# Both attention stages of a prefill-and-decode layer joined into one stage on TensorE, with the expert gate computed by a sigmoid

## Chip, cores and metric

One core of one Trainium2 chip. The time is in microseconds of device time for one execution of the whole program, the slowest core's; here there is only one. Engines: PE is TensorE, DVE is VectorE, ACT is ScalarE, POOL is GpSimd, SP is the engine that issues most DMAs.

## What is computed

One transformer layer for a prompt of 1040 tokens (16 meta tokens and 1024) and 32 sample tokens with a cache of 2048 each, all in float32: a norm and a projection, two kinds of attention side by side, an output projection, and a layer of 32 experts of which each token uses two. What the change touches is the prompt's attention and the experts' gate:

```python
# stick-breaking heads: 8 of width 64
z = q.k / 8 ;  visible = k_pos < q_pos
log_keep = where(visible, -softplus(z), 0)
between  = reverse_cumsum(log_keep) - log_keep
w = where(visible, exp(log_sigmoid(z) + between), 0) ;  out = w @ v
# differential heads: 4 pairs of width 64, values 128 wide
p = softmax(where(k_chunk <= q_chunk, q.k / 8, -inf)) ;  a = p[0] - lam * p[1] ;  out = a @ v
# expert
h = silu(x @ w_gate) * (x @ w_up) ;  y = h @ w_down
```

## The kernel before, in words

The program is a sequence of blocks, each with one instruction stream per engine, written out by hand in its order, and semaphores between them; a barrier ends each block. `project` (L187) makes queries and keys transposed in SBUF and stores keys and values. `attend_sb` (L592) and then `attend_df` (L825) do the attention of the 1024 first prompt tokens. `stacked` (L1081) does the last 16 prompt tokens and the samples, `mix_out` the output projection, `route` the choice of experts, `experts` (L2084) the products, `combine` the end.

Both attention stages go over 32 jobs (i, r): i is the block of 128 queries (0 to 7), r one of four pairs of heads. A job of block i has i+1 tiles of 128 keys; the differential one has 16 keys more, since a chunk of 64 tokens sees itself. Float32 products run as two passes on PE.

*Stick-breaking.* PE makes the scores of both heads from 64-row products in chunks of up to 512 keys, adds the mask by a bf16 product with the identity (L688, L692; two buffers `psZ` of two banks), ScalarE writes sigmoid(-z) into `E` (L766), VectorE runs one scan over both heads (L798) which gives the products of the keeps, PE transposes them in groups of two key tiles (L705, three banks `psT`), ScalarE copies them out (L775), PE multiplies them with the differences of neighbouring value rows `dv` (L722, 128 x 64 products, one per head, side by side), and VectorE keeps the result (L804). GpSimd forms `dv` (L675). In step k PE interleaves the transposes and values of job k with the scores of job k+2, group by group.

*Differential.* PE makes the scores (L906, three buffers of 1024 keys; the 16 keys above 1024 go through `psTd`, L924), VectorE takes each row's maximum from PSUM (L1051), ScalarE the exponential with its sum (L1008), VectorE reciprocal, factor and mix of the two maps (L1064 to L1067), PE transposes the mix in groups of four tiles through one bank `psTd` (L936), ScalarE copies it out (L988, the 16-key tile by L992), PE multiplies with the values (L950, full 128 x 128, the last tile 16 rows), and ScalarE keeps the result (L1016).

*Experts.* For each tile of 128 rows PE computes `psG` = rows x (gate, up) (L2205). ScalarE copies it to SBUF (L2255, which frees `psG`) and takes exp(-gate) (L2257); VectorE adds one, takes the reciprocal and multiplies twice (L2296 to L2302). PE transposes that (L2193) in the midst of the next tile's L2205, and does the down product (L2218).

Other rows shown below belong to other parts: L2186 is the transpose of the experts' input rows on PE. L1467 copies score chunks out of PSUM with the sign turned while it keeps the running minimum, in `stacked`; L1374 is the exponential there, with the table load before it. L1933 is a memset on GpSimd, L2375 a power on GpSimd in `combine`.

## Time and profile before

| | us |
|---|---|
| median of 3 runs | 1426.29 (1421.44 to 1430.97) |
| the profiled execution | 1429.9 |
| its span, first to last instruction | 1427.8 |
| mean granted TensorE clock | 0.899 |
| first stick-breaking transpose | 374.0 |
| last stick-breaking result kept (L804) | 516.5 |
| last differential result kept (L1016) | 702.4 |

The profile is of one execution. Its times are microseconds from the first instruction; "busy" counts an engine's instructions and not its waits. The granted clock is the share of full speed (2.4 GHz) that PE was given: 1.00, or 0.50 which is 1.2 GHz. In a window row the engine's numbers stand in the order PE, weight loads of PE, DVE, ACT, POOL; a row of a single line's window has that line's engine alone.

### The profile page before, as it was taken

How to read it: one execution, taken by the hardware profiler on the slowest of the kernel's cores; microseconds unless marked ns; L12 is line 12 of the kernel's file. 1: busy time of each engine (PE TensorE's matmuls, PEld its weight loads, DVE VectorE, ACT ScalarE, POOL GpSimd, SP SyncE). 2: the span in 40 equal slices, each digit the busy share in tenths (PEclk: the TensorE clock that was granted, in tenths of full speed). 3: DMA queues.
4: the chain of work that ended last, by engine and by line, in shares of the span. 5: the costliest groups of instructions: out<-in, count | busy, mean ns of one | idle time of the engine just before them, and what ended most of it. 6: DMA issues, size and time to landing. Idle time of an engine off the chain costs nothing. (4 is left out here: it accounts for less than half of the span.)

```text
span 1427.8 us, 21020 instructions
## 1 busy us (share of the span) xinstructions
PE 1222.1 (86%) x7697; PEld 904.9 (63%) x7697; DVE 646.8 (45%) x1122; ACT 522.5 (37%) x1015; POOL 195.7 (14%) x325
## 2 busy tenths in 40 slices
PE   5999999998599988888789499954999999999910
PEld 5999999998355555556566388833555555555510
DVE  4432124420466643465454354355455445545436
ACT  3422212211255543355554322210445444444511
POOL 1102110112300000000000111110122222222115
PEclk9999999999599975699897699975999999999955
DMA  5312211211500000000184532136798999989546
GB/s 170 109 38 69 96 57 31 92 66 42 177 1 1 1 1 15 10 13 16 67 295 137 170 119 85 45 136 254 269 331 297 317 326 323 320 318 320 205 176 214
DMA packets 76152, 204.56 MB, mean 143 GB/s; under 512 B 13657, under 2 KB 34393, under 8 KB 67632
## 3 DMA queue, kind: packets, MB, share of 16 engines
q1 hardware_dynamic: 60416, 168.46, 34.3%
q0 software_dynamic: 15664, 35.09, 6.8%
q8 instruction: 52, 0.85, 0.3%
q14 instruction: 20, 0.16, 0.0%
HBM read 183.97 MB, written 37.09 MB: 155 GB/s over the span
## 5 line engine op out<-in xcount | busy, mean ns | idle before, releaser
L561 PE MATMUL psP<-w_hi,xn_hi 128*128 128x256 f32 (+1 forms) x864 | 249.3, 289 | 3.1 <-DVE xn_lo L446 2.0
L561 PE MATMUL psP<-w_lo,xn_hi 128*128 128x256 f32 (+1 forms) x864 | 243.8, 282 | 0.0
L561 PE MATMUL psP<-w_hi,xn_lo 128*128 128x256 f32 (+1 forms) x864 | 242.9, 281 | 0.0
L2205 PE MATMUL psG<-w_gu,xgT 128*128 (+1 forms) x528 | 240.4, 599 | 2.3 <-ACT xgT L2241 2.3
L2205 PEld LDWEIGHTS psG<-w_gu,xgT 128*128 128x128 f32 x528 | 98.5, 192 | 102.5 <-issue 97.2
L561 PEld LDWEIGHTS psP<-w_hi,xn_hi 128*128 128x128 f32 (+1 forms) x864 | 157.6, 182 | 4.2 <-DVE xn_lo L446 2.4
L561 PEld LDWEIGHTS psP<-w_lo,xn_hi 128*128 128x128 f32 (+1 forms) x864 | 157.6, 182 | 0.0
L561 PEld LDWEIGHTS psP<-w_hi,xn_lo 128*128 128x128 f32 (+1 forms) x864 | 157.5, 182 | 0.0
L357 ACT ACTIVATE nat<-psP 128x256 f32<-128x256 f32 (+1 forms) x104 | 39.9, 383 | 234.9 <-PE psP L561 234.9
L2307 DVE TENSOR_TENSOR down_lo<-w_dn,down_hi 128x1024 fp32r<-128x1024 f32 x66 | 77.9, 1222 | 81.2 <-ACT down_hi L2249 81.2
L798 DVE TENSOR_TENSOR_SCAN E<-E,edge 128x257 f32<-128x257 f32 (+7 forms) x32 | 84.0, 2625 | 0.5 <-ACT E L766 0.5
L950 PE MATMUL psOd<-v_df,wTd 128*128 128x128 f32 (+1 forms) x344 | 68.3, 341 | 7.4 <-ACT wTd L992 7.4
L950 PEld LDWEIGHTS psOd<-v_df,wTd 128*128 128x128 f32 (+1 forms) x344 | 55.8, 234 | 18.1 <-ACT wTd L992 13.3
L2249 ACT ACTIVATE down_hi<-w_dn 128x1024 fp32r (+1 forms) x66 | 65.8, 1048 | 0.0
L1836 PE MATMUL psYm<-wo_hi,mT_hi 128*128 128x512 f32 (+1 forms) x144 | 58.4, 406 | 2.7 <-issue 2.7
L775 ACT ACTIVATE wT<-psT 128x512 f32<-128x512 f32 (+1 forms) x80 | 43.7, 552 | 45.3 <-PE psT L705 44.8
L2268 ACT ACTIVATE y<-psYe 128x1024 f32<-128x1024 f32 x33 | 33.8, 1024 | 71.4 <-PE psYe L2218 42.6
L2218 PE MATMUL psYe<-down_hi,hT_hi 128*128 128x512 f32 x132 | 55.8, 423 | 4.2 <-DVE hT_lo L2312 4.2
L2298 DVE RECIPROCAL ex<-ex 128x256 f32<-128x256 f32 x33 | 57.8, 1753 | 1.1
L1619 POOL MEMSET nh<- 128x4 f32 x1 | 0.1, 106 | 419.9 <-POOLq L158 419.9
L2255 ACT ACTIVATE gate_up<-psG 128x512 f32<-128x512 f32 x33 | 19.7, 597 | 103.5 <-PE psG L2205 103.5
L2296 DVE TENSOR_SCALAR ex<-ex 128x256 f32<-128x256 f32 x33 | 10.2, 308 | 104.0 <-ACT ex L2257 104.0
(313 smaller groups left out, 2155.1 us busy)
## 6 DMA issues: line engine op xcount, KB each, us to landing
w_gu<-in_w_gate SPq DMA_DIRECT2D x33, 1024.0 KB, 7.3
w_gu<-in_w_up SPq DMA_DIRECT2D x33, 1024.0 KB, 7.2
w_dn<-in_w_down SPq DMA_DIRECT2D x33, 1024.0 KB, 7.4
w<-in_w_in SPq DMA_DIRECT2D x18, 512.0 KB, 3.7
y<-expert_rows SPq DMA_DIRECT2D x16, 512.0 KB, 6.7
Kc<-in_cache_sb_k SPq DMA_DIRECT2D x4, 1024.0 KB, 5.9
Vc<-in_cache_sb_v SPq DMA_DIRECT2D x8, 512.0 KB, 6.7
Kc<-in_cache_diff_k SPq DMA_DIRECT2D x4, 1024.0 KB, 10.6
```

The source lines that it names most:

```text
L357: nc.scalar.activation(nat[u % NAT][0:m, :], ps[0:m, :], ACT.Copy, scale=QSCALE if kind == "q" else 1.0).then_inc(proj_kept, 1)
L561: last = nc.tensor.matmul(psP[0:m, u % NPS, 0:BW], x[:, c, tok], y[b % 2][:, c, :], start=first, stop=final)
L775: nc.scalar.activation(wT[G % NW][:, 0:m, :], psT[:, G % NTP, 0:P * m].rearrange("p (x q) -> p x q", q=P), ACT.Copy).then_inc(T_kept, 1)
L798: nc.vector.tensor_tensor_scan(u[:, ::-1], u[:, ::-1], edge[:, EDGE - n:EDGE + n + 1], 1.0, ALU.mult, ALU.max).then_inc(scanned, 1)
L950: last = nc.tensor.matmul(psO[:, 0:DFV], wT[wgroup_of[("w", j, n)] % NW][0:m, x, :], v, start=(n == 0 and x == 0), stop=(n == len(gr) - 1 ...
L1836: last = nc.tensor.matmul(psY[0:m, t % 2, 512 * n:512 * n + 512], x[t % 2][:, c, 0:m], y[n][:, c, :], start=first, stop=final)
L2205: last = nc.tensor.matmul(psG[:, :].rearrange("p (o g f) -> p o g f", o=1, g=2), xgT[:, c, :], gu5[:, ds(slot, 1), :, c, :], start=(c == 0 ...
L2218: last = nc.tensor.matmul(psY[:, n, :], x[:, c, :], w[:, c, 512 * n:512 * n + 512], start=first, stop=final)
L2249: nc.scalar.activation(dh[:, c:c + 1, :], dn4[:, ds(slot, 1), c, :], ACT.Copy).then_inc(dh_ready, 1)
L2268: nc.scalar.activation(y[:, :], psY[:, :, :].rearrange("p n f -> p (n f)"), ACT.Copy).then_inc(y_kept, 1)
L2298: nc.vector.reciprocal(ex[:, :], ex[:, :]).then_inc(dve_own, 1)
L2307: nc.vector.tensor_tensor(dl[:, c:c + 1, :], dn4[:, ds(slot, 1), c, :], dh[:, c:c + 1, :].bitcast(F32), ALU.subtract).then_inc(dl_ready, 1)
```

## The change

The two attention functions become one, `attend`, whose step k holds both kinds: values of job k-1, transposes of job k, scores of job k+2. PE goes through a step in five blocks: 128 x 64 (stick values), 128 x 128 (masks, transposes, differential values), 64-row (first score chunks), 128 x 128 (masks, second transposes), 64-row (further score chunks). Keys are cut into even chunks (1040 into three). Each kind has one score buffer per head in PSUM, transposes of sticks go in groups of four key tiles through two banks, and both kinds share one bank `psO` for their results in turn. ScalarE computes tanh(z/2) and GpSimd turns it into the sigmoid. The differential scores are copied to SBUF by VectorE with the running minimum, and exponentiated there in one piece. The reciprocal of the sums and the factor go to GpSimd, as a power and a product. The stick results are written over the stick queries. The experts' gate is a sigmoid read from PSUM, followed by two products from PSUM; PE waits for the second of them before it writes `psG` again.

```diff
-    E/psZ x2 buffers, psT x3 banks, psO                # attend_sb
-    psZ = ... [P, 3, 1024] ; psT = [P, 512] ; psO      # attend_df
+    psZs = [P, 2, 512] ; psZd = [P, 2, 512] ; psTs = [P, 2, 512] ; psTd = [P, 512] ; psO = [P, 512]
+    def even(n):
+        step = 16 * -(-n // (16 * -(-n // 512)))
+        return [(a, min(a + step, n)) for a in range(0, n, step)]
...
 # SP
+        sp.dma_start(v_df[:, :, :], src.rearrange("(t p) n -> p t n", p=P)).then_inc(v_df_in, 16)
         sp.dma_start(v[:, half:, :], ...) ; sp.dma_start(dv[:, half:, :], ...)
-        sp.dma_start(g["v_df"][:, :, :], ...).then_inc(g["v_df_in"], 16)
+        for n in range(FULL):
+            sp.wait_ge(od_kept, HP * (n + 1))
+            sp.dma_start(g["mixd"][P * i:P * i + P, 512:D], mix[n % 2][:, :]).then_inc(mix_stored[n % 2], 16)
...
 # GpSimd
+        def sigmoid(j, c):
+            pool.wait_ge(tanh_done, s_unit[(j, c)] + 1)
+            nc.gpsimd.tensor_scalar(u, u, -0.5, 0.5, ALU.mult, ALU.add).then_inc(sig_done, 1)
+        def factors(j):
+            pool.wait_ge(p_ready, 2 * j + 2)
+            nc.gpsimd.tensor_tensor(rZ[:, 2 * j:2 * j + 2], Z[:, 2 * j:2 * j + 2], minus[:, :], ALU.pow)
+            nc.gpsimd.tensor_scalar(cf[:, j:j + 1], Z[...], rZ[...], g["lam"][:, 4:5], ALU.mult, ALU.mult)
+        for k in range(-2, NJ):
+            if 0 <= k + 1 < NJ:
+                if len(s_chunks(k + 1)) > 1:
+                    sigmoid(k + 1, 1)
+                factors(k + 1)
+            if k + 2 < NJ:
+                sigmoid(k + 2, 0)
...
 # PE: scores wait for the one buffer, results for the shared bank
+            pe.wait_ge(tanh_done, u)          # s_scores
+            pe.wait_ge(z_kept, 2 * u)         # d_scores
+            pe.wait_ge(od_kept, j)            # s_values
+            pe.wait_ge(os_kept, j + 1)        # d_values
+        for k in range(-2, NJ + 1):
+            if k >= 1:
+                s_values(k - 1)
+            s_mask(k + 1, 1) ; d_mask(k + 1, last)      # where there is more than one chunk
+            if k >= 1 and len(d_groups(k - 1)) > 2:
+                d_transposes(k - 1, 2)
+            s_transposes(k, 0)
+            d_values(k - 1)
+            d_transposes(k, 0)
+            s_scores(k + 2, 0) ; d_scores(k + 2, 0) ; s_mask(k + 2, 0) ; d_mask(k + 2, 0)
+            s_transposes(k, 1) ; d_transposes(k, 1)
+            s_scores(k + 2, 1) ; d_scores(k + 2, c) for c >= 1
...
 # ScalarE, step k
+            keep_Td(k - 1, 2) ; half_tanh(k + 1, 1) ; keep_Ts(k, 0) ; softmax_exp(k + 1, 0) ; keep_od(k - 1)
+            keep_Td(k, 0) ; softmax_exp(k + 1, 1) ; half_tanh(k + 2, 0) ; keep_Ts(k, 1) ; keep_Td(k, 1)
...
 # VectorE, step k
+            keep_os(k - 1) ; keep_z(k + 1, last) ; scan(k + 1) ; keep_z(k + 2, 0) ; mix_maps(k + 1)
+            keep_z(k + 2, 1)                             # where there are three chunks
...
 # experts
-                pe.wait_ge(gu_kept, t)
+                pe.wait_ge(h_ready, t)
-            nc.scalar.activation(gu[:, :], psG[:, :], ACT.Copy).then_inc(gu_kept, 1)
-            nc.scalar.activation(ex[:, :], gu[:, 0:DE], ACT.Exp, scale=-1.0).then_inc(exp_done, 1)
+            nc.scalar.activation(ex[:, :], psG[:, 0:DE], ACT.Sigmoid).then_inc(gate_done, 1)
-            tensor_scalar(ex, ex, 1.0, None, ALU.add) ; reciprocal(ex, ex)
-            tensor_tensor(ex, gu[:, 0:DE], ex) ; tensor_tensor(h, gu[:, DE:2 * DE], ex)
+            nc.vector.tensor_tensor(ex[:, :], psG[:, 0:DE], ex[:, :], ALU.mult).then_inc(dve_own, 1)
+            nc.vector.tensor_tensor(h[:, :], psG[:, DE:2 * DE], ex[:, :], ALU.mult).then_inc(h_ready, 1)
```

The steps of ScalarE and VectorE are shown with the calls of one step on a line or two; a call whose job or chunk doesn't exist is left out by the code.

## Rows read from the trace of the kernel before

**Rows 1.** The page: busy time of each engine (share of the span) and instructions.

```profile
PE 1222.1 (86%) x7697; PEld 904.9 (63%) x7697; DVE 646.8 (45%) x1122; ACT 522.5 (37%) x1015; POOL 195.7 (14%) x325
```

**Rows 2.** Windows by stage: length, busy time (instructions), granted clock, DMA.

```profile
374.00:517.00 143.00, 136.89 (x1108) 78.86 (x1108) 91.90 (x63) 78.14 (x126) 10.88 (x8) 0.95 0.06 20
517.00:703.00 186.00, 160.64 (x832) 104.74 (x832) 89.45 (x182) 90.27 (x265) 0.00 (x0) 0.77 0.03 11
520.50:595.50 75.00, 66.20 (x240) 38.59 (x240) 26.81 (x70) 27.04 (x97) 0.00 (x0) 0.50 0.03 11
990.00:1366.00 376.00, 362.72 (x1260) 210.20 (x1258) 185.26 (x231) 173.77 (x232) 80.41 (x131) 0.98 0.84 297
```

**Rows 3.** Windows of L804, four stick-breaking tiles each: blocks 0 and 6.

```profile
375.00:386.00 11.00, 1.40 (x4) 0.50 0.58 214
...
468.50:494.00 25.50, 1.40 (x4) 1.00 0.00 1
```

**Rows 4.** Windows of L1016, four differential tiles each: blocks 2 and 5.

```profile
555.50:580.50 25.00, 1.47 (x4) 0.50 0.04 13
...
626.50:648.50 22.00, 1.47 (x4) 1.00 0.04 14
```

**Rows 5.** Timeline of the first expert tiles: start us, us, engine, line.

```profile
1004.39 3.70 PE L2205 MATMUL psG<-w_gu,xgT 128*128 128x512 f32 x8 [1.18 <-ACT xgT L2241]
...
1018.86 3.60 PE L2205 MATMUL psG<-w_gu,xgT 128*128 x8
...
1022.29 1.04 PE L2186 MATMUL psXe<-const,xg 128*128 128x128 f32 x8
```

**Rows 6.** Timeline of a stick-breaking step, 499.8 to 502.1.

```profile
499.80 1.13 PE L688 MATMUL psZ<-kT_sb,qT_sb 64*128 64x512 f32 x4
...
500.86 0.66 PE L705 MATMUL psT<-const,E 128*128 128x128 f32 x4
...
501.44 0.66 PE L722 MATMUL psO<-wT,dv 128*64 128x128 f32 x8
```

**Rows 7.** Waits, 517 to 704: who for whom, us in total, times, longest.

```profile
PEld psTd L936 <- ACT wTd L988: 19.0, 20, 1.1
```

**Rows 8.** Instructions by line and form, 353 to 517.2: busy us, mean ns, idle.

```profile
L722 PE MATMUL psO<-wT,dv 128*64 128x128 f32 x576 | 49.6, 292 | 5.5 <-ACT wT L775 4.6
L705 PE MATMUL psT<-const,E 128*128 128x128 f32 x288 | 49.1, 291 | 0.3 <-DVE v_lastT L817 0.3
...
L798 DVE TENSOR_TENSOR_SCAN E<-E,edge 128x2049 f32<-128x2049 f32 x4 | 17.7, 4417 | 0.0
...
L675 POOL TENSOR_TENSOR dv<-dv,v_sb 128x512 f32<-128x512 f32 x8 | 11.9, 1520 | 10.3 <-DMA dv<-out_sb_v_prompt 10.3
```

**Rows 9.** Instructions by line and form, 517.2 to 704.

```profile
L950 PE MATMUL psOd<-v_df,wTd 128*128 128x128 f32 x288 | 52.4, 329 | 7.4 <-ACT wTd L992 7.4
...
L950 PE MATMUL psOd<-v_df,wTd 16*128 16x128 f32 x56 | 17.5, 403 | 0.0
...
L1008 ACT ACTIVATE C<-psZd,nm 128x1024 f32<-128x1024 f32 x8 | 8.8, 1106 | 0.0
```

**Rows 10.** Line L1467: duration ns min/median/max, first and last start us.

```profile
L1467 DVE TENSOR_SCALAR_CACHE_REDUCE zs<-psZ,nms x10: 233/750/752, 711.0 to 775.3; 128x512 f32<-128x512 f32 x7, 128x32 f32<-128x32 f32 x2, 128x16 f32<-128x16 f32 x1
L1467 DVE DVE_READ_ACCUMULATOR zs<-psZ,nms x10: 82/82/84, 711.6 to 775.4; 128x1 f32 x10
```

**Rows 11.** GpSimd's instructions by line and form.

```profile
L1933 POOL MEMSET xg<- 128x1024 f32 x1 | 0.9, 946 | 3.4 <-POOLq L167 3.4
```

**Rows 12.** Timeline of the last stage: one power alone, one beside VectorE.

```profile
1382.54 0.58 POOL L2375 TENSOR_TENSOR rs<-ss,nh 128x1 f32<-128x1 f32 x1
...
1388.76 1.59 POOL L2375 TENSOR_TENSOR rs<-ss,nh 128x1 f32<-128x1 f32 x1
```

**Rows 13.** Timeline of the last expert tile.

```profile
1354.24 0.44 PE L2193 MATMUL psH<-const,hid 128*128 128x128 f32 x2 [0.53 <-DVE hid L2302]
```

**Rows 14.** Line L1374, its table loads.

```profile
L1374 ACT ACT_TABLE_LOAD  x2: 1283/1283/1283, 716.7 to 767.7; - x2
```

More of the change, by code:

```diff
@@ L668, in _, with difference @@
     def _(pool):
-        nc.gpsimd.memset(dv[0:1, 0, :], 0.0).then_inc(first_zero, 1)
-        for t in range(FULL):
+        def difference(t):
             if t == 0:
@@ L725, in values @@
[L725 to L745 removed]
+            last.then_inc(pvs_done, 1)
@@ new lines, in d_scores @@
+        def d_scores(j, c):
+            i, r = djobs[j]
+            a, b = d_chunks(j)[c]
+            m0 = P * i
+            u = d_unit[(j, c)]
+            if u >= 1:
+                pe.wait_ge(z_kept, 2 * u)
+            for h in range(2):
+                d = slice(64 * h, 64 * h + 64)
+                last = nc.tensor.matmul(psZd[:, h, 0:b - a], g["qT_df"][d, r, m0:m0 + P], g["kT_df"][d, r, a:b],
+                                        start=True, stop=(b <= m0))
+            if b <= m0:
+                last.then_inc(zd_full, 1)
@@ new lines, in d_mask, with d_transposes @@
+        def d_mask(j, c):
+            a, b = d_chunks(j)[c]
+            m0 = P * djobs[j][0]
+            lo = max(a, m0)
+            if lo < b:
+                for h in range(2):
+                    last = nc.tensor.matmul(psZd[:, h, lo - a:b - a], identb[:, :], d_maskb[:, lo - m0:b - m0],
+                                            start=False, stop=True)
+                last.then_inc(zd_full, 1)
+        def d_transposes(j, n):
+            G = d_group[(j, n)]
+            if n == 0:
+                pe.wait_ge(mixed, j + 1)
+            if G >= 1:
+                pe.wait_ge(Td_kept, G)
+            for x, (a, m) in enumerate(d_groups(j)[n]):
+                last = nc.tensor.transpose(psTd[0:m, P * x:P * x + P], Cb[j % 3][:, a:a + m], g["ident"])
+            last.then_inc(Td_full, 1)
@@ new lines, in d_values @@
+        def d_values(j):
+            i, r = djobs[j]
+            pe.wait_ge(Td_kept, last_of(d_group, d_groups, j) + 1)
+            pe.wait_ge(os_kept, j + 1)
+            if j == 0:
+                pe.wait_ge(v_df_in, 16)
+            c = slice(DFV * r, DFV * r + DFV)
+            tiles = [t for gr in d_groups(j) for t in gr]
+            for x, (a, m) in enumerate(tiles):
+                val = v_df[0:m, a // P, c] if a < FULL * P else g["vtail_df"][0:m, c]
+                last = nc.tensor.matmul(psO[:, 0:DFV], wTd[0:m, x, :], val, start=(x == 0),
+                                        stop=(x == len(tiles) - 1))
+            last.then_inc(pvd_done, 1)
@@ L778, in _ @@
[L778 to L790 removed]
+            nc.scalar.activation(view(j)[:, :, a:b], psZs[:, :, 0:b - a], ACT.Tanh, scale=0.5).then_inc(tanh_done, 1)
@@ new lines, in _ @@
+        for k in range(-2, NJ + 1):
+            now = 0 <= k < NJ
+            if k >= 1 and len(d_groups(k - 1)) > 2:
+                keep_Td(k - 1, 2)
+            if 0 <= k + 1 < NJ and len(s_chunks(k + 1)) > 1:
+                half_tanh(k + 1, 1)
+            if now:
+                keep_Ts(k, 0)
+            if 0 <= k + 1 < NJ:
+                softmax_exp(k + 1, 0)
+            if k >= 1:
+                keep_od(k - 1)
+            if now:
+                keep_Td(k, 0)
+            if 0 <= k + 1 < NJ:
+                softmax_exp(k + 1, 1)
+            if k + 2 < NJ:
+                half_tanh(k + 2, 0)
+            if now and len(s_groups(k)) > 1:
+                keep_Ts(k, 1)
+            if now and len(d_groups(k)) > 1:
+                keep_Td(k, 1)
```

596 lines of the change are left out of this document (226 added, 370 removed).

## The prediction

> **What bounds the kernel now.** I read the page first. TensorE (PE) is busy 86% of the span, VectorE 45%, ScalarE 37%, GpSimd 14% [rows 1]. A busy PE is not one at its peak, so the windows by stage come next. They show the two attention stages as 143 us (stick-breaking, 374 to 517) and 186 us (differential, 517 to 703), both with PE busy most of the time; the differential one has a mean granted clock of 0.77, because PE ran at half clock (1.2 GHz) for 75 us of it, from 520.5 to 595.5 [rows 2]. The chunks are too small for DMA to matter there: its share is 0.06 and 0.03. Then the period of a tile, from windows that hold four tiles each: stick-breaking 2.75 us in block 0 and 6.4 us in block 6 [rows 3]; differential 6.25 us in block 2 at half clock, 5.5 us in block 5 at full [rows 4].
>
> What fills a period? A pass of 128 columns costs PE 0.11 us: eight transposes take 1.04 us of which the last one's tail is 0.27. A pass of 512 columns costs 0.43 us, (3.60-0.59)/7 [rows 5]. In a stick-breaking step the scores take two such passes (both heads side by side), 0.86 us, yet the next block starts 1.06 us after them: 0.20 us more. The four transposes after it need 0.44 and give way after 0.58: 0.14 more [rows 6]. So each change of the array's mode (64 rows, 128 x 64, 128 x 128) costs about 0.16 us. A stick-breaking step of 7 key tiles has 0.65 us of passes per tile and 0.12 of masks, 4.7 us; with nine changes 6.15; it takes 6.4. A differential step of 6 key tiles has 4.0 us of passes and about four changes, 4.6, and takes 5.5: the rest is waits for ScalarE to empty the one PSUM bank of transposed weights, 19.0 us in all for the weight loads alone [rows 7]. So PE's passes, its changes of mode, short waits and the clock bound both stages, in that order.
>
> **The joint stage, PE.** All passes stay. With n key tiles (block i has n = i+1) a step has, for each tile, values 0.22 (576 instructions for 288 tile-heads, two heads side by side), stick transposes 0.22 [rows 8], differential transposes 0.11, differential values 0.22 (288 instructions for 144 tiles) [rows 9], and 0.21 of scores for either kind: 1.2n. The tile of 16 keys, masks included, adds 0.8. Its 16-row values (0.40 us each as recorded [rows 9]) and its 16-column transpose are modes of their own, so "five blocks" are five changes plus four: nine, 1.45 us, where two separate steps have about thirteen. Per step 1.2n+2.25: 3.45 us for n=1, 11.85 for n=8, and over 32 steps 4 x 61.2 = 245 us.
>
> **What then comes late.** Both score tiles now have one buffer per head, so a second chunk waits until the first is read. For n=5 to 8 this closes a ring: scan of the next tile on VectorE, copy of the differential scores' first chunk, PE's second chunk and the stick values of the next step, mask, tanh on ScalarE, the affine step on GpSimd, the next scan. Its prices: scan 4.42 us at n=8 [rows 8] for 2049 elements, so 0.55 less for each key tile fewer (256); a copy of a chunk with its minimum 0.75 us for 512 columns, the read of the accumulator 0.08 [rows 10], so 1.3 us for two heads of 352 and 1.5 for 448; tanh or exponential of 1024 elements 1.1 us [rows 9].
>
> GpSimd's affine step on two heads of a chunk isn't in this trace. Nearest below: its memset of 1024 elements, 0.95 us [rows 11]. Above: its subtraction of 512 elements with two inputs, 1.52 us [rows 8], doubled, 3.0. I take 1.2 for 1024, near the memset, as it has one input. Its power and product for the softmax factors replace VectorE's reciprocal and product: a power alone takes 0.58 us and 1.59 beside a VectorE instruction [rows 12]; I take 1.5 for the pair, at most 3. The Trainium skill (GPSIMD Engine Reference, Engine selection) calls elementwise work on GpSimd about twice as slow with two inputs and roughly line-rate with one; the first part agrees with the 1.52 us of 512 elements [rows 8], and by it, had it held for one input too, the step would cost near the 3.0.
>
> The ring for n=7: scan 3.9, copy 1.4, PE's chunk 1.15, values and mask 2.2, tanh 1.0, GpSimd 1.1 and hand-overs 0.3: 11.1 against PE's 10.65. For n=8 the 1040 keys make three chunks: the third copy stands behind the mixing of the maps (1.3) on VectorE, and PE's third chunk and so the next step's values wait for it: 13.8 against 11.85. For n=4 the differential has two chunks with only 0.6 us of PE work between: 8.0 against 7.05. For n=5 and 6 PE waits for the tanh behind the first exponential: 8.9 and 9.7. For n=1 the loop transposes, copy, exponential, GpSimd's factors, mixing is 4.2; n=2 4.8, n=3 5.95. Sum of the steps: 4 x 66.4 = 265 us.
>
> The first transposes start at 374 as now: the wait for the last value rows before them stays. The filling and draining of one more step come to -2. So the bare end is 637. Now every hand-over that the sums leave out: 0.25 us per stick step and 0.9 per differential step above; I take 0.6 a step, 19 us. Half clock goes on as in block 0 now [rows 3], 6 us. That puts the end of attention at 662 instead of 703: 41 us gained. Where the stall of the transposed bank goes, the score buffers are what is late next.
>
> **Edits that cost nothing or nearly.** One block barrier and one table load go between the stages (1 us, within the 41). The load of the differential values (2 MB) now goes ahead of the second half of the stick values on SP's queue; those are wanted only in block 4, 100 us later. The store of the mixed rows stands on SP's queue behind all loads, as before. The mixed stick rows now overwrite the stick queries; each piece's queries were read two steps before, so no wait comes of it. Nothing after attention overlaps it, since a barrier ends each stage.
>
> **The experts.** Sigmoid instead of copy, exponential, add, reciprocal takes some 2.7 us out of ScalarE's and VectorE's chain, but a tile's period is set by PE: 362.7 of 376 us busy [rows 2]. The new wait stands before the next tile's gate product; ahead of it are the transposes and the down product, 3.7 us, and the sigmoid with two products from PSUM takes about 1.8. So it gives only where PE waits for that chain: once behind the second tile's inputs (1.18 us [rows 5], of which 0.6 goes) and once at the last tile, 0.53 [rows 13]. 1 us; if a table load of 1.28 us [rows 14] falls into the first, 0.
>
> **Sum.** 41+1 = 42 us. The profiled execution took 1429.9 us around a span of 1427.8; it becomes 1388. The median of the runs shown is 1426.3, 3.6 less, so the forecast is 1384 us.
>
> **Rivals.** (a) *The clock lags.* Now PE stayed at half clock for 75 us of differential work though 66.2 of them were busy [rows 2]; in the stick-breaking stage it rose after block 0 [rows 3]. A joint step has the work of both. At half clock the passes double: steps of 5.5, 7.9, 10.3 and 12.7 us for n=1 to 4 in place of 4.2, 4.8, 6.0, 8.0. Through block 1 that is 12 us more than my sum has, 1396; through block 2 29 more, 1413; through block 3 48 more, 1432. For it: the differential half of each step is just what lay at half clock. Against: denser blocks and shorter gaps.
> (b) *The clock never recovers before block 5.* The same mechanism through n=5: 15 us a step against 8.9 adds 25 more: 1457, slower than before. It decides from block 3 on: every block past it at half clock costs over 20 us, and the whole gain is 42.
> (c) *GpSimd is the ring.* With 3.0 us for 1024 elements each of the 16 steps with two stick chunks grows by about 1.5 us, 24 us: 1408. For it: the only rows with real elementwise work there are slow [rows 8, 12]. Against: one input, and VectorE reads PSUM or waits meanwhile.
> (d) *Tanh and exponential want different tables.* Each change loads one for 1.28 us, as the sigmoids and exponentials of the later stage do now [rows 14]; two changes in 32 steps add 82 us: 1466. The Trainium skill (ScalarE: Activation LUTs, Table sets) lists tanh in the exponential's set; that speaks against this rival, and no run here shows it yet.
> (e) *Better:* no left-over waits (19 us less): 1365.
>
> **How the numbers follow.** Forecast 0.62; (a) 0.16, half of it under 1412; (b) 0.04; (c) 0.08; (d) 0.04; (e) 0.06. A measurement of this kernel tells about 1% from no change, 14 us: faster means under 1412. Forecast, (e), (c) and half of (a) give 0.84 faster, the other half of (a) 0.08 the same, (b) and (d) 0.08 slower. The range reaches down to (e) and its unknown prices, 1360, and up to 1414 over (c) and the first half of (a); the second half of (a), (b) and (d), 0.16, are left out.
>
> **What would show it.** Right: one attention stage of about 290 us from 374; VectorE idle before the scan for the GpSimd step when n is 5 or more; steps of about 11 us in block 6 and 14 in block 7; the half clock over by 395; no table load inside the stage; an expert stage shorter by about 1 us with the same period. Wrong: half clock past 420 (a, b); an affine step over 2 us (c); PE idle over 1 us per step for another reason in blocks 1 to 5, which my 0.6 doesn't hold.

## The result, and the profile after

The kernel after takes 1358.9 us (median of 4 runs, 1356.8 to 1360.0), the kernel before beside it 1428.6 (1421.4 to 1431.4): a ratio of 0.952, interval 0.948 to 0.956. That is faster by 70 us where 42 were forecast, and 1 us below the lower end of the range. The profiled execution took 1360.0 us around a span of 1358.2; before it was 1429.9 and 1427.8.

The page of the kernel after, its first part, against [rows 1]:

```profile
PE 1161.7 (86%) x7681; PEld 887.9 (65%) x7681; DVE 580.6 (43%) x1131; ACT 495.4 (36%) x926; POOL 274.9 (20%) x438
```

The shares hardly moved. PE is as busy as before, in a shorter span. The windows tell more. First the joined stage as a whole, then by stretches of about one block each, then the experts (columns as in [rows 2]: PE, weight loads, DVE, ACT, POOL, clock, DMA share, GB/s):

```profile
374.00:638.50 264.50, 240.84 (x1898) 168.19 (x1896) 181.38 (x309) 156.01 (x323) 89.19 (x115) 0.94 0.04 15
374.00:399.00 25.00, 22.29 (x119) 13.51 (x117) 12.51 (x35) 12.19 (x40) 9.98 (x17) 0.68 0.22 82
399.00:423.00 24.00, 20.09 (x142) 12.50 (x142) 14.58 (x29) 14.09 (x36) 8.68 (x13) 0.93 0.03 12
423.00:450.00 27.00, 24.17 (x195) 16.35 (x194) 19.61 (x41) 15.86 (x35) 10.65 (x14) 1.00 0.03 11
450.00:480.00 30.00, 27.93 (x240) 20.05 (x241) 22.65 (x45) 18.90 (x42) 11.68 (x16) 1.00 0.03 10
480.00:514.00 34.00, 33.47 (x284) 23.61 (x283) 27.90 (x45) 23.00 (x50) 12.80 (x17) 1.00 0.03 9
514.00:552.00 38.00, 37.88 (x317) 26.36 (x316) 31.38 (x44) 26.09 (x50) 14.60 (x17) 1.00 0.02 8
552.00:613.00 61.00, 53.27 (x404) 36.87 (x403) 44.11 (x63) 34.72 (x58) 17.86 (x19) 0.94 0.02 5
...
922.20:1296.00 373.80, 361.56 (x1262) 210.44 (x1262) 117.01 (x165) 155.52 (x199) 78.76 (x131) 0.99 0.84 299
```

Attention ends at 638.1 instead of 702.4: 64 of the 70 us are there. The mean clock of the stage is 0.94; the stretch of 75 us at half clock [rows 2] is gone, what is left is 374 to 386.7 and five dips of 3.4 us. And from 480 to 552 PE is busy 71.35 of 72 us: it waits for almost nothing there. In the shorter steps before, from 374 to 480, it idles 11.5 us, and from 552 to 613 7.7 us; with the end of the stage that makes 23.7 us. Who waits there for whom, in the waits of the whole stage (us in total, times, longest), against [rows 7]:

```profile
DVE E L969 <- POOL E L713: 10.4, 16, 1.5
PEld psZd L801 <- DVE Cb L990: 19.7, 20, 2.9
PE psZd L801 <- DVE Cb L990: 11.2, 8, 2.3
PE psO L836 <- DVE qT_sb L975: 6.7, 8, 1.2
```

The wait for the transposed bank is no longer among them. The differential score buffer is what is late (19.7), as forecast. What PE itself waits for in the short steps is read from the same view between 374 and 480:

```profile
PE psO L836 <- DVE qT_sb L975: 6.7, 8, 1.2
PE psZd L801 <- DVE Cb L990: 2.6, 4, 0.7
PE psZs L749 <- ACT E L897: 1.5, 3, 0.7
```

The longest of these is new: both kinds share one result bank, so the differential values wait until VectorE has taken the stick result out of it. No term of the forecast holds it. The lines of the stage, against [rows 8, 9]: products and transposes first, then the new GpSimd work, the longest scan and mix:

```profile
L788 PE MATMUL psO<-wTs,dv 128*64 128x128 f32 x576 | 42.8, 298 | 2.0 <-ACT wTs L906 2.0
L771 PE MATMUL psTs<-const,E 128*128 128x128 f32 x286 | 41.3, 282 | 0.0
L836 PE MATMUL psO<-v_df,wTd 128*128 128x128 f32 x288 | 38.9, 281 | 7.8 <-DVE qT_sb L975 6.7 <-DMA v_df<-out_diff_v_prompt 0.7 <-ACT wTd L920 0.4
...
L713 POOL TENSOR_SCALAR E<-E 128x1024 f32<-128x1024 f32 x12 | 13.7, 1139 | 30.5 <-ACT E L897 30.4
L718 POOL TENSOR_TENSOR rZ<-Z,minus_one 128x2 f32<-128x2 f32 x31 | 27.8, 898 | 99.4 <-ACT Cb L927 99.4
L969 DVE TENSOR_TENSOR_SCAN E<-E,edge 128x2049 f32<-128x2049 f32 x4 | 17.7, 4426 | 4.7 <-POOL E L713 4.7
L998 DVE SCALAR_TENSOR_TENSOR Cb<-Cb,cf,Ca 128x1040 f32<-128x1040 f32 x4 | 7.3, 1814 | 1.6 <-POOL cf L721 1.6
```

The differential values (L836) are as many as before, 288, and their busy time fell from 52.4 to 38.9 us: part of them ran at half clock before.

The step, from one differential result kept to the next (starts of L937 in the timeline), mean of the four in which PE makes the scores of a block with n key tiles:

| n | PE's work, forecast | with its ring, forecast | after |
|---|---|---|---|
| 3 | 5.85 | 5.95 | 6.39 (one dip of the clock in it) |
| 4 | 7.05 | 8.0 | 6.96 |
| 5 | 8.25 | 8.9 | 7.80 |
| 6 | 9.45 | 9.7 | 8.69 |
| 7 | 10.65 | 11.1 | 9.84 |
| 8 | 11.85 | 13.8 | 14.68 |

The steps of n = 4 to 7 are shorter than even PE's work for n. In part that is because the first of the four take transposes and values of older, smaller jobs. But it holds for the last of the four as well, whose jobs are all of size n. These are such steps for n = 2, 4, 6 and 8, in the run with the late third chunk (below), where the clock is full in all of them:

```profile
398.06:403.20 5.14, 4.18 (x34) 2.82 (x35) 3.65 (x8) 3.10 (x9) 1.62 (x3) 1.00 0.01 3
448.04:455.20 7.16, 6.58 (x58) 4.59 (x55) 5.15 (x12) 4.38 (x12) 2.50 (x3) 1.00 0.01 2
512.19:521.13 8.94, 8.94 (x79) 6.51 (x78) 7.34 (x12) 6.14 (x14) 2.66 (x4) 1.00 0.01 2
594.09:605.79 11.70, 11.70 (x100) 8.31 (x100) 8.93 (x16) 7.64 (x14) 4.16 (x4) 1.00 0.01 1
```

PE is busy 4.18, 6.58, 8.94 and 11.70 us, where 1.2n + 2.25 gives 4.65, 7.05, 9.45 and 11.85. The slope is right, and the constant is 0.5 too large up to n = 6 (4.18 - 2.4 = 1.78); the section on the prediction says why. The four steps of n = 8 stand out. In the timeline of one of them (start us, us, engine, line, operands, idle before it and its releaser):

```profile
576.33 4.43 DVE L969 TENSOR_TENSOR_SCAN E<-E,edge 128x2049 f32<-128x2049 f32 x1 [0.88 <-POOL E L713]
...
581.69 0.85 PE L801 MATMUL psZd<-kT_df,qT_df 64*128 64x352 f32 x4
581.80 1.99 DVE L998 SCALAR_TENSOR_TENSOR Cb<-Cb,cf,Ca 128x1040 f32<-128x1040 f32 x1 [0.18 <-POOL cf L721]
583.71 0.57 DVE L990 TENSOR_SCALAR_CACHE_REDUCE Ca<-psZd,nm 128x352 f32<-128x352 f32 x1
...
584.85 1.49 PE L801 MATMUL psZd<-kT_df,qT_df 64*128 64x336 f32 x4 [2.31 <-DVE Cb L990]
586.27 2.64 PE L788 MATMUL psO<-wTs,dv 128*64 128x128 f32 x28
```

Read it from below: the stick values wait behind PE's third score chunk, that for VectorE to copy the second, and the copy stands behind the mix of 1.99 us. PE is idle 2.31 us.

### The profile page after: what moved, and what is told of

Read it like the earlier page. It is cut to its first block and busy times, and to the rows that moved or that the text cites. A ratio compares the mean times of both kernels' runs of the same rounds, so it can differ in the third digit from the quotient of the medians.

```text
span 1358.2 us, 20920 instructions
## 1 busy us (share of the span) xinstructions
PE 1161.7 (86%) x7681; PEld 887.9 (65%) x7681; DVE 580.6 (43%) x1131; ACT 495.4 (36%) x926; POOL 274.9 (20%) x438
## 5 line engine op out<-in xcount | busy, mean ns | idle before, releaser
L969 DVE TENSOR_TENSOR_SCAN E<-E,edge 128x257 f32<-128x257 f32 (+7 forms) x32 | 84.4, 2638 | 10.8 <-POOL E L713 10.8
L897 ACT ACTIVATE E<-psZs 128x768 f32<-128x768 f32 (+5 forms) x48 | 38.8, 808 | 57.9 <-PE psZs L758 56.1
L836 PE MATMUL psO<-v_df,wTd 128*128 128x128 f32 (+1 forms) x344 | 51.1, 289 | 7.8 <-DVE qT_sb L975 6.7
L749 PE MATMUL psZs<-kT_sb,qT_sb 64*128 64x384 f32 (+5 forms) x192 | 46.9, 569 | 12.6 <-DVE df_maskb L1003 9.8
L1785 PE MATMUL psYm<-wo_hi,mT_lo 128*128 128x512 f32 (+1 forms) x144 | 57.2, 398 | 0.0
L1785 PE MATMUL psYm<-wo_lo,mT_hi 128*128 128x512 f32 (+1 forms) x144 | 57.2, 397 | 0.0
L801 PE MATMUL psZd<-kT_df,qT_df 64*128 64x272 f32 (+9 forms) x224 | 46.1, 492 | 11.4 <-DVE Cb L990 11.2
L2188 ACT ACTIVATE xgT<-psXe 128x1024 f32<-128x1024 f32 x34 | 34.9, 1028 | 53.1 <-PE psXe L2133 53.1
```

What stands on the lines that cost most here:

```text
L749: last = nc.tensor.matmul(psZs[:, h, 0:b - a], g["qT_sb"][d, r, P * i:P * i + P], g["kT_sb"][d, r, a:b], start=True, stop=(b < s_keys(j)))
L801: last = nc.tensor.matmul(psZd[:, h, 0:b - a], g["qT_df"][d, r, m0:m0 + P], g["kT_df"][d, r, a:b], start=True, stop=(b <= m0))
L836: last = nc.tensor.matmul(psO[:, 0:DFV], wTd[0:m, x, :], val, start=(x == 0), stop=(x == len(tiles) - 1))
L897: nc.scalar.activation(view(j)[:, :, a:b], psZs[:, :, 0:b - a], ACT.Tanh, scale=0.5).then_inc(tanh_done, 1)
L969: nc.vector.tensor_tensor_scan(u[:, ::-1], u[:, ::-1], edge[:, EDGE - n:EDGE + n + 1], 1.0, ALU.mult, ALU.max).then_inc(scanned, 1)
L1785: last = nc.tensor.matmul(psY[0:m, t % 2, 512 * n:512 * n + 512], x[t % 2][:, c, 0:m], y[n][:, c, :], start=first, stop=final)
```

## Experiments

All kernels below keep the whole computation. Attention's end is the last PE instruction of the attention stages in the profiled execution: 702.4 before, 638.1 after.

**Apart again, with the new code.** Each engine's loop runs twice, once with the calls of one kind, once with those of the other:

```diff
-        for k in range(-2, NJ + 1):            # each engine: both kinds in step k
+        for S in (True, False):                # all stick steps, then all differential steps
+            for k in range(-2, NJ + 1):
...
-                pe.wait_ge(od_kept, j)         # s_values
+                pe.wait_ge(os_kept, j)
```

> The kernel after with all its new code, but the steps of the two kinds one after another in the same stage: all 32 stick-breaking steps, then all 32 differential ones. Nothing is left out. Theory of the filled waits (the 19 us of left-over hand-overs of the forecast do not come because the other kind's work lies over each wait): apart, each kind shows its waits again, 0.25 and 0.9 us a step as before or more (one score buffer now), 13 changes of mode instead of nine (20 us), and the short differential blocks fall to half clock: 1420 us or more, with PE idle over 1 us a step in both halves. Rival: what made the stage short is the rewriting of each kind (even chunks, products from PSUM, factors on another engine), and joining adds little: 1365 to 1380.

Measured: 1435.7 us, ratio 1.007 (1.002 to 1.011) to the kernel before. Attention ends at 723.3. Its windows, the two kinds:

```profile
374.00:523.50 149.50, 131.21 (x1114) 82.93 (x1116) 95.22 (x63) 75.03 (x94) 85.36 (x54) 0.94 0.06 21
523.50:723.40 199.90, 164.74 (x816) 103.29 (x816) 81.57 (x257) 89.09 (x240) 33.30 (x64) 0.78 0.03 10
```

PE idles 18 us in the first half and 35 in the second, 1.7 us for each pair of steps, where the joined kernel idles 24 in all. The new code by itself is no gain. The old kernel idles only 31 us in its two stages: the new code apart waits more than the old, since GpSimd's affine step lies under VectorE's scan (last section) and the differential kind has one score buffer (21.7 us of PE's waits in the second half end with VectorE's copy out of it). The rival falls.

**The same with the differential tiles descending**, to take the clock out:

```diff
-    djobs = [(i, r) for i in range(FULL) for r in range(HP)]
+    djobs = [(i, r) for i in reversed(range(FULL)) for r in range(HP)]
```

> The new code with the two kinds one after another, and the differential tiles descending, so that their short blocks do not stand in a row behind the stick-breaking tail. Theory: this takes the clock out of the comparison of apart and joined; the differential half, 200 us at a mean clock of 0.78, loses 25 to 30 us, and the time is 1405 to 1412 us: what is left over the joined kernel, 45 to 55 us, is then changes of mode and waits alone. Rival: apart, the half clock moves to the end of the stage and little is gained: 1425 or more.

Measured: 1425.2 us, ratio 1.000 (0.997 to 1.004); attention ends at 701.6, 22 us earlier than with ascending tiles, but the time is on the rival's side (the profiled execution with ascending tiles was one of its slower ones, 1444.2 us). The first differential result came only at 547.9, 27 us after the last stick one (a tile of three chunks fills slowly, and at half clock), and the clock fell again at 683.6. So apart, with less half clock (76 us between 340 and its end, against 48 joined), the stage is still 63 us longer than joined. Of these some 31 are idle time of PE, 24 its own work and 8 the clock (table in the next section).

**The kernel before, differential tiles descending.** The same in `attend_df`:

```diff
-    jobs = [(i, r) for i in range(FULL) for r in range(HP)]
+    jobs = [(i, r) for i in reversed(range(FULL)) for r in range(HP)]
...
-        for i in range(FULL):
-            sp.wait_ge(o_kept, HP * (i + 1))
+        for n in range(FULL):
+            i = jobs[HP * n][0]
+            sp.wait_ge(o_kept, HP * (n + 1))
```

> The kernel before, with the differential tiles taken from block 7 down to block 0; nothing is joined. In the kernel before PE was at half clock for 75 us at the start of that stage, where the short blocks stood. Theory: that clock was a large part of the gain (an estimate from the steps at 6.25 us in block 2 against 5.5 in block 5 puts it at about 30 us); with dense steps first PE rises at once, and the time falls by 20 to 30 us, to 1399 to 1409. Rival: the clock was worth little, since the passes at half clock lay over other waits, or the same short blocks fall to half clock at the end of the stage instead: 1420 to 1430.

Measured: 1403.8 us, ratio 0.986 (0.980 to 0.993). The differential stage, against [rows 2]:

```profile
515.00:677.00 162.00, 135.34 (x832) 89.34 (x832) 89.12 (x182) 90.28 (x264) 0.00 (x0) 0.95 0.03 12
```

It has 832 matmuls as before, idles 26.7 us as before (186 - 160.6 = 25.4), and PE's busy time fell from 160.6 to 135.3. That is the clock: 25 us of the old kernel's time came of taking the short blocks in a row behind the last stick-breaking tiles, and could be had by one line and its bookkeeping. What the joining brings beyond is 677.0 - 638.1 = 39 us; the table in the next section puts 30 of them down to less work of PE and 9 to less waiting.

**The kernel after, differential tiles descending**, the one line above in the joined kernel.

> The kernel after, with the differential tiles descending against the ascending stick-breaking ones, so that each step holds about nine key tiles. Theory of the rings (the steps of blocks 4 to 7 exceed PE's work by 20 us in all because both kinds are long at once): with long against short PE's work, 245 us in all, bounds each step but the four with three differential chunks, and the time falls by 5 to 20 us, to 1339 to 1354. Rival one: three chunks in one buffer cost the same wherever they stand, and a long differential tile beside a short stick-breaking one leaves its waits unfilled (the copy, the exponential and the mixing of the maps take about 7 us a step): slower by 5 to 25 us, 1364 to 1384. Rival two: order does not matter, 1355 to 1362.

Measured: 1352.2 us, ratio 0.951 (0.944 to 0.957) to before. Attention ends at 631.2, 7 us earlier. From 427.5 to 610.8, 24 steps, the step is 183.3/24 = 7.64 us, nearly even:

```profile
427.00:610.00 183.00, 174.60 (x1470) 121.65 (x1469) 134.94 (x220) 120.64 (x253) 84.49 (x92) 1.00 0.03 10
```

PE's work by the forecast's formula is 245 us over 32 steps, 7.65 a step, and it is tempting to call the formula confirmed. It isn't: PE is busy 174.6 of the 183 us, 7.28 a step, and the rest are waits (5.1 us for VectorE's copy out of the score buffer). The even steps give back 13 us at the start, where the first long tile's result comes at 390.6 instead of 377.6. The difference in the times, 7 us, is about as large as the runs' spread; in the traces the stage is shorter by as much.

**GpSimd's affine step in two instructions.**

```diff
-            nc.gpsimd.tensor_scalar(u, u, -0.5, 0.5, ALU.mult, ALU.add).then_inc(sig_done, 1)
+            nc.gpsimd.tensor_scalar(u, u, -0.5, 0.0, ALU.mult, ALU.add).then_inc(half_done, 1)
+            pool.wait_ge(half_done, s_unit[(j, c)] + 1)
+            nc.gpsimd.tensor_scalar(u, u, 1.0, 0.5, ALU.mult, ALU.add).then_inc(sig_done, 1)
```

> The kernel after, with GpSimd's affine step done in two instructions, each as long as the one (1.14 us for 1024 elements). The values are the same. Theory of the ring through GpSimd: in blocks 6 and 7, and less in 4 and 5, each step grows by up to 1.1 us: 8 to 14 us more, 1367 to 1373; blocks 0 to 3 do not change. Rival one: PE bounds these steps and the affine step is hidden: under 3 us more. Rival two: it is on every step's path: 0.6 to 1.1 us times 32, 25 us or more.

Measured: 1372.5 us, 13.6 above the kernel after. The steps of n = 2 to 4 did not change (6.96 at n = 4 in both); those of n = 5 to 8 grew to 8.16, 9.40, 10.72 and 15.42, by 0.36, 0.72, 0.88 and 1.46 (against 13.96 in an execution of the kernel after that began at the same clock). The added instruction took 0.94 us for the chunks of n = 5, 1.08, 1.29 and 1.35 for those up to n = 8. The ring through GpSimd is real, then, and in the kernel after it was 0.4 to 0.6 us shorter than the step for n = 5 to 7. As a term of the sum it was nothing there. The time was within the expected 1367 to 1373.

**Two more changes of mode**: PE makes the first chunks kind by kind.

```diff
-                s_scores(k + 2, 0) ; d_scores(k + 2, 0) ; s_mask(k + 2, 0) ; d_mask(k + 2, 0)
-            s_transposes(k, 1) ; d_transposes(k, 1)
+                s_scores(k + 2, 0) ; s_mask(k + 2, 0)
+            s_transposes(k, 1)
+                d_scores(k + 2, 0) ; d_mask(k + 2, 0)
+            d_transposes(k, 1)
```

> The kernel after, with PE's first score chunks and second groups of transposes taken kind by kind: in steps with two groups (blocks 4 to 7, and with a second differential group from block 3) the order becomes scores, transposes, scores, transposes, two more changes of the array's mode per step. Theory: a change costs 0.16 us and PE bounds the step, so 16 to 20 steps by 0.32 us, 5 to 6 us more: 1364 to 1365. Rival: PE's slack in the ring-bound steps of blocks 4 to 7 takes them up, 0 to 2 us more; or moving the differential scores later lengthens the ring by more than the changes cost: over 8 us more.

Measured: 1369.7 us, 10.8 above the kernel after; attention ends at 645.4, 7.5 later than in the execution of the kernel after that began at the same clock (637.9, below). The steps of n = 4, 6 and 7 grew by 0.42, 0.37 and 0.34 us, 0.17 to 0.21 for each of two changes; n = 5 by 0.11, n = 8 not at all, since those steps wait for the third chunk anyway. That is 5 us in these steps, as the theory had it. The rest of the 7.5 lies in the first blocks: the edit adds changes there too, which the expectation left out, and the first differential result comes 1.8 us later. The 10.8 us in the medians are on the side of the rival (over 8), but the traces show no longer ring: PE idles 20.2 us in the stage against 22.6, and its own work grew by 9.7. Counted in the trace (an instruction whose rows or columns differ from those before it), the stage has 258 changes against 205, so 0.18 us for each. The price of 0.16 was nearly right, and it is paid where PE bounds the step. The Trainium skill (TensorEngine Tiling (Array Packing), Key Properties) says that changing the tiling mode drains TensorE. The trace agrees, at 0.17 to 0.21 us a change.

**The third chunk.** First VectorE's order alone, then PE's as well:

```diff
 # VectorE
+            keep_z(k + 2, 1)                 # where there are three chunks
             mix_maps(k + 1)
-            keep_z(k + 2, 1)
 # PE, second kernel only
             s_values(k - 1)
+            d_scores(k + 1, 2)
...
-            d_scores(k + 2, 2)
```

> The kernel after, with VectorE copying the second of three differential chunks before it mixes the maps of the tile before, not behind. Only the four tiles of block 7 have three chunks; their steps take 14 to 15.6 us against about 11.9 of PE's work. Theory: the third chunk waits for that copy behind the mixing (1.8 us), so four steps lose up to 1.8 us each: 4 to 7 us less, 1352 to 1355. Rival: the mixing is then late by the copy, and PE waits for the mixed maps instead: within 2 us of 1359.

> The same as the run before, and PE takes the third differential chunk's scores in the next step, behind the stick-breaking values, in place of at the end of its own step. Theory: those values no longer wait for a copy, and the four steps come down to 12 us: 6 to 10 us less than the kernel after, 1349 to 1353. Rival: the third chunk's copy and the exponential behind it are then late, and the step stays as long: 1352 to 1359.

Measured: 1348.3 us (1342.3 to 1354.7), ratio 0.945 (0.938 to 0.953), and 1347.6 (1342.7 to 1351.7), ratio 0.942 (0.936 to 0.949). The four long steps come down from 14.68 us to 12.59 and then to 11.32. In the second kernel PE has no gap left there:

```profile
553.00:597.00 44.00, 43.93 (x369) 30.89 (x368) 34.53 (x57) 29.47 (x51) 15.05 (x16) 1.00 0.02 7
```

So the stall cost 4 x (14.68 - 11.32) = 13.4 us, of which three dips of the clock at 571.1, 584.7 and 615.4 are a part. The rivals of both runs fall. The times are 11 us under that of the kernel after, each, which is more than either theory had (4 to 7 and 6 to 10), and they don't tell the two versions apart; the steps do.

**Both once more on one chip.**

> The kernel after, unchanged, as the measure for the three runs beside it: 1355 to 1362 us, and attention over at 638 to 639 us of the span.

> The kernel with the third chunk's scores in the next step and its copy before the mixing, unchanged, beside the kernel after on the same chip. Theory: 8 to 13 us less than the kernel after. Rival: the difference came of the clock at the stage's start, which differed between those profiles: within 4 us of it.

Measured: 1357.9 us (1349.4 to 1360.7) and 1349.9 (1343.4 to 1358.4); ratios to before 0.951 (0.946 to 0.956) and 0.946 (0.941 to 0.951). The version with the late third chunk is 8 us faster than the kernel after by the medians; the intervals overlap a little, the steps in the traces don't. Attention ended 15.7 us earlier (622.2 against 637.9): 4 x (13.96 - 11.32) = 10.6 for the third chunk, and about 5 for the clock, which was at half until 402.4 in the one and until 381.7 in the other. So the rival, the clock at the start, carries a third of what this pair of profiles shows, and the third chunk two thirds. Half of the 15.7 was given back later: the next stage took 93.0 us instead of 91.5, and the experts 376.4 instead of 370.3, neither of which the edit touches.

**Passes at the start that keep PE busy**, on the version with the late third chunk:

```diff
+        def idle_passes(n):
+            for _ in range(n):
+                nc.tensor.matmul(psTs[:, 0, :], g["ident"], g["qT_sb"][:, 0, 0:512], start=True, stop=True)
+        idle_passes(5)
         pe.wait_ge(masks_ready, 1)
...
             if k == -1:
+                idle_passes(8)
                 pe.wait_ge(vl_in, 16)
```

> The kernel with the late third chunk, and 13 added passes of 512 columns on PE whose result nobody reads, 5 at the start of the stage and 8 while PE waits there for the last value rows (5.7 us idle, clock at half). They take away nothing. Theory: the half clock of block 0 (steps of 5.4 us against 4.2 in the prediction's sum) comes of that idle time, and with PE kept busy it rises before the first values: 3 to 7 us less than without the passes. Rival: the passes run past the wait and only delay the first transposes, by up to 2 us, and the clock stays at half until about 387 us as before: 0 to 2 us more.

Measured: 1354.6 us (1349.8 to 1357.3), 4.6 more than without them by the medians, whose intervals overlap; in the traces attention ends 9.0 us later (631.2 against 622.2). The clock rose before the first values, as the theory had it, and then fell again, which neither theory nor rival had:

```profile
355.00:365.60 10.60, 4.95 (x6) 2.19 (x7) 2.62 (x8) 1.28 (x1) 0.70 (x2) 0.52 0.33 112
365.60:382.60 17.00, 14.99 (x77) 7.67 (x75) 5.42 (x19) 4.41 (x18) 5.80 (x9) 1.00 0.86 302
382.60:406.50 23.90, 23.33 (x105) 14.22 (x103) 10.04 (x29) 10.52 (x35) 7.81 (x13) 0.50 0.03 12
```

The eight later passes had full clock, and then block 0 got half of it, for 24 us in which PE was busy 98%. The passes were also too many: the eight (two passes each, being float32) took 7.1 us together and ran 6 us past the wait. The experiment does not show what block 0 would cost with a clock that stays.

**The experts' part alone**, in the kernel before:

```diff
-            nc.scalar.activation(gu[:, :], psG[:, :], ACT.Copy).then_inc(gu_kept, 1)
-            nc.scalar.activation(ex[:, :], gu[:, 0:DE], ACT.Exp, scale=-1.0).then_inc(exp_done, 1)
+            nc.scalar.activation(ex[:, :], psG[:, 0:DE], ACT.Sigmoid).then_inc(gate_done, 1)
...
+            nc.vector.tensor_tensor(ex[:, :], psG[:, 0:DE], ex[:, :], ALU.mult).then_inc(dve_own, 1)
+            nc.vector.tensor_tensor(h[:, :], psG[:, DE:2 * DE], ex[:, :], ALU.mult).then_inc(h_ready, 1)
```

> The kernel before with only the experts' part of the change (sigmoid in place of copy, exponential, add, reciprocal; the gate product waits for the hidden rows). Theory, as in the prediction: about 1 us less than the kernel before, 1427 to 1428 us, and it shows only in the expert stage (gate products 358 us from first to last in the kernel before, about 357 here). Rival: the experts carry more of the 70 us than forecast, 3 us or more less, since the time between the end of attention and the combine also shrank by about 4 us.

Measured: 1427.0 us, ratio 0.999 (0.996 to 1.003). By the interval the edit is worth anything from 6 us gained to 4 lost, so the runs tell neither 1 us from 0 nor from the rival's 3. The traces don't show a gain either. The stage took 375.0 us before, 373.8 after and 376.2 here, 370.3 in the kernel after's second profile.

## Why the prediction was right and wrong

The sum for the joined stage was 245 of PE's work, 20 for rings, -2 for filling and draining, 19 for left-over hand-overs and 6 of half clock: 288 us from 374. It took 264.5. To see which terms were off, I split each stage into PE's idle time, what the half clock costs, and the rest, PE's work at full clock. The price of the half clock comes from two steps with the same jobs, the first in a second profile of the kernel after, at half clock, the second in the run with the late third chunk, at full:

```profile
390.04:396.56 6.52, 6.40 (x27) 3.73 (x28) 2.74 (x7) 2.99 (x9) 1.66 (x3) 0.50 0.00 0
387.13:391.83 4.70, 3.62 (x27) 2.27 (x28) 2.96 (x8) 2.99 (x9) 1.62 (x3) 1.00 0.00 0
```

PE is busy 6.40 us in the one and 3.62 in the other, so 0.43 of its busy time at half clock is the clock's. With this estimate (us, attention alone, from 374; changes of mode counted in the traces):

| | length | PE idle | busy at half clock | its cost | PE's work | changes |
|---|---|---|---|---|---|---|
| forecast | 288 | 37 | | 6 | 245 | 288 |
| kernel after | 264.5 | 23.7 | 28.9 | 12.4 | 228.4 | 204 |
| kernel after, second profile | 264.3 | 22.6 | 30.5 | 13.1 | 228.6 | 205 |
| late third chunk, second profile | 248.6 | 16.0 | 10.3 | 4.4 | 228.2 | 209 |
| new code apart, descending | 328.0 | 55.2 | 48.4 | 20.8 | 252.0 | 293 |
| kernel before | 328.4 | 30.9 | 88.9 | 38.2 | 259.3 | 330 |
| kernel before, descending | 303.4 | 32.9 | 27.8 | 12.0 | 258.5 | 328 |

That the work comes out the same for the same kernel at different clocks (228.4 and 228.6, 259.3 and 258.5) supports the 0.43. So the forecast failed in two steps of the sum, PE's work by 17 us and the waits by 13, and 6 more of half clock hid part of it: -17 - 13 + 6 is the difference of 24.

*PE's work, 245.* Too large by 17 us, the largest error of the sum. The slope of 1.2 a key tile was right. The constant of 2.25 a step was not: nine changes of mode were forecast, and there are 204 in 32 steps, 6.4 each, so at the forecast's 0.16 us 13 of the 17. Five blocks and four changes for the 16 keys was the forecast's count. But the transpose with 16 columns costs no change; in the step from 512.19 it is one of three that follow each other at 0.11 us, 0.49 us in all with the last one's tail of 0.27:

```profile
514.58 0.49 PE L823 MATMUL psTd<-const,Cb 128*128 128x128 f32 x3
```

The 16-row values are a mode of their own: their starts lie 0.20 to 0.21 us apart where the others' lie 0.11. They were paid for twice, in the 0.40 us each "as recorded" and in the nine. The steps of n = 2 have six changes, those of n = 4 and 6 seven, and with the late third chunk those of n = 8 eight.

*Left-over hand-overs, 0.6 us a step, 19 us.* This failed too. I took the waits that each kind shows when it runs alone (0.25 and 0.9 us) and carried half of them into every step. But such a wait is time in which PE had nothing of its own kind ready. In the joined step the other kind's passes stand in that place of PE's order, and from 480 to 552 PE idles 0.65 us in some eight steps, under 0.1 each. The same code with the kinds apart idles 53 us. It is not so in the short steps: from 374 to 480 PE idles 11.5 us, 0.7 a step, 6.7 of it for the result bank that the two kinds share. All waits together were forecast at 37 us and came to 23.7.

*Rings, 20 us.* Forecast were 7.8 us in the steps of n = 8 and 12 in the others. In the steps of n = 8 the third chunk costs 13.4 us, of which 8.7 are idle time and the rest is mainly the clock of three dips. The copy behind the mix was named as the cause and is it; the mix took 1.99 us in those steps instead of 1.3. At n = 4 the ring of the second chunk is there, smaller than forecast: PE waits 0.7 us for VectorE's copy before that chunk (2.6 us in four steps, above). At n = 6 and 7 there is none. There I closed the ring with prices of the job's own size, where the values and transposes in it are of smaller jobs.

*Half clock, 6 us.* The start cost about 5 us, nearly as forecast, and the five dips the rest of the 12.4. The forecast "over by 395" held in the first profile (386.7) and not in three others with the same beginning or nearly (402.4 in the second of the kernel after, 402.8 with two more changes of mode, 404.5 with the doubled affine step).

*The clock in the kernel before* was in the forecast only unsaid: the sum counted every pass at full speed, so it contained these 25 us without naming them. By the table the 64 us of attention are 31 of PE's work, 26 of half clock and 7 of waits. Of the 39 us that joining brings beyond the order of the tiles, 30 are PE's work: it has 124 changes of mode fewer, 22 us at the 0.18 us measured for one, and what the other 8 are stays open. The forecast had this gain in it (nine changes for about thirteen; counted are 6.4 for 10.3). Rival (a), the clock lagging through block 1 or more, and (b) did not occur in any profile of the joined kernel, though with a half clock until 404.5 (a) came near.

*GpSimd.* The affine step was put at 1.2 us for 1024 elements and took 1.14. Power and product: 1.5 forecast, 0.90 + 0.34 measured, means of 31. Rival (c) did not occur, and the last section tells what that hung on. *Tables*, rival (d): no load within the stage, one before it at 359.7.

*The experts, 1 us.* 1.2 in the profiles, not separable from the spread. In detail half right: the idle time of 0.53 us at the last tile [rows 13] is gone, the gap before the second tile's products stayed (1.18 before [rows 5], 1.11 after), since its releaser is the copy of the transposed rows (L2188) and not the hidden ones. The sigmoid's table is loaded once, at 927.1, while PE makes the first tile's product.

*Rival (e)*, "no left-over waits, 1365", came nearest, at a chance of 0.06. That it came so near is in part luck: the waits it kept (18 us) are 6 less than the 23.7 measured, its half clock is 6 too small, and its work of PE is 17 too large. The forecast of a faster kernel (0.84) was right, and so was its reason, fewer changes of mode and filled waits; the sizes of both were off.

## What to carry to other kernels

When two streams of work are interleaved on the engine that bounds both, don't carry their separate waits over where the steps are long: sum the engine's own work, add only rings that are longer than a step by the sizes of the jobs truly in it, and look for the buffer that has no second copy. Count the changes of mode in the order as it is written, and check the engine's busy time against the sum before calling the sum right: a step that comes out as forecast can be too much work and too little waiting. Before joining two stages, look at the clock of each: a run of short jobs at half clock may be had back by the order alone (25 us for one line here). And when an edit's gain in its stage is not the gain in the time, compare the clock of the stages behind it before explaining the difference.

## What was not expected of the hardware

*A scan on VectorE stops GpSimd, and GpSimd slows VectorE's mix.* In the kernel with the kinds apart, GpSimd's and then VectorE's timeline of two steps:

```profile
503.59 1.05 POOL L713 TENSOR_SCALAR E<-E 128x1024 f32<-128x1024 f32 x1 [0.56 <-ACT E L903]
505.84 4.10 POOL L713 TENSOR_SCALAR E<-E 128x1024 f32<-128x1024 f32 x1 [1.21 <-ACT E L903]
510.20 1.05 POOL L713 TENSOR_SCALAR E<-E 128x1024 f32<-128x1024 f32 x1 [0.26 <-ACT E L903]
```

```profile
504.67 4.43 DVE L976 TENSOR_TENSOR_SCAN E<-E,edge 128x2049 f32<-128x2049 f32 x1 [2.04 <-POOL E L713]
509.01 0.33 DVE L982 TENSOR_SCALAR qT_sb<-psO,v_lastT 128x128 f32<-128x128 f32 x1
```

The same affine step takes 1.05 us with no scan beside it and 4.10 with 3.25 us of it under the scan, 504.67 to 509.10: it stands nearly all the time that the scan runs. The scan takes 4.43 us either way. The mix over 1040 keys is the other case: 1.30 us without GpSimd beside it (all four in the kernel apart, the last of the kernel after) and 1.99 with an affine step of 1.05 under it, which isn't slowed. The Trainium skill (SBUF — State Buffer, SBUF: two separate sides) has the rule: the ports that VectorE shares with GpSimd are an exclusive lock, taken for the whole instruction by whichever starts first, a VectorE instruction with two SBUF inputs among them. By that rule the affine step would end its own 1.05 us after the scan, at 510.15, and it ended at 509.94; the mix, begun 0.15 us behind an affine step, would be held back by 0.90 and took 0.69 longer. At n = 4 the kernel after shows both orders: where the mix began first (433.16, 439.75, 453.57) the affine step took 1.28 to 1.51 us, and where the affine step began first (446.62) it took 1.04 and the mix 1.58 instead of 0.63 to 0.77. The lines of the kernel apart, against L713, L718 and L998 above:

```profile
L713 POOL TENSOR_SCALAR E<-E 128x1024 f32<-128x1024 f32 x12 | 24.7, 2056 | 15.9 <-ACT E L903 15.8
L718 POOL TENSOR_TENSOR rZ<-Z,minus_one 128x2 f32<-128x2 f32 x32 | 22.4, 700 | 165.9 <-ACT Cb L933 165.9
...
L1005 DVE SCALAR_TENSOR_TENSOR Cb<-Cb,cf,Ca 128x1040 f32<-128x1040 f32 x4 | 5.2, 1303 | 9.6 <-POOL cf L721 9.6
```

In the joined order the steps on the ring fall before the scan or beside the mix, and only the power (0.70 alone, up to 1.77 under the scan) pays. No affine step of the joined stage lies under a scan, and so none came to the 2 us that were to show rival (c). In the kernel apart they average 2.06 us; that the joined kernel would have been bound by GpSimd with such steps was not run.

*The clock fell while PE was busy*: 0.50 from 382.6 to 406.5 with PE busy 23.3 of 23.9 us, after 17 us at full clock with 15.0 busy. Busy time before it is not enough to tell when it falls.

*The spread of the runs sits in the clock of stages that nobody changed.* The stage after attention (943 matmuls in each) took 83.7 us with the doubled affine step, at a mean clock of 0.96, and 93.0 us in the last version with the late third chunk, at 0.88:

```profile
657.60:741.30 83.70, 73.00 (x943) 51.83 (x943) 39.90 (x67) 38.84 (x73) 0.00 (x0) 0.96 0.67 227
```

```profile
625.10:718.10 93.00, 80.57 (x943) 57.06 (x943) 39.99 (x67) 38.85 (x73) 0.00 (x0) 0.88 0.61 204
```

PE's busy time makes up 7.6 of these 9.3 us. A difference of some 8 us between kernels can be this alone; the end of the stage that was edited is the sharper measure.
